# A layer with 16,384 single-neuron experts: chosen rows gathered and handled on VectorE, or every expert for every token on TensorE with a gate matrix

**Trace summary.** How to read it: one execution, slowest core, us unless ns; L and a number is a source line. 1 busy time by engine, 2 the same in 40 slices (tenths; PEclk the granted TensorE clock), 3 DMA queues, 4 the chain that set the end, 5 groups by cost and what they waited for, 6 DMA issues and landing times. The chain is left out here.

```text
span 4736.8 us, 31795 instructions
## 1 busy us (share of the span) xinstructions
PE 2004.4 (42%) x8760; PEld 1692.0 (36%) x8760; DVE 3778.6 (80%) x7049; ACT 643.0 (14%) x1480; POOL 2862.8 (60%) x2349
## 2 busy tenths in 40 slices
PE   3867365636311487364213775542215434310000
PEld 3746354525211476253213664442104433310000
DVE  0233988696999796978998887879998878799899
ACT  1211121110100221111011211100011111100000
POOL 0000067466776776557767675568767867688776
PEclk7768666858655758576656586676556666665555
DMA  5315299869987999799878998899879999999999
GB/s 131 127 57 167 60 209 228 207 199 334 351 316 273 334 367 384 252 329 358 318 282 318 336 394 293 295 360 327 304 257 377 389 360 350 370 351 319 379 410 364
DMA packets 529921, 1401.81 MB, mean 296 GB/s; under 512 B 47760, under 2 KB 223376, under 8 KB 528976
## 3 DMA queue, kind: packets, MB, share of 16 engines
q0 software_dynamic: 317856, 1149.91, 68.4%
q1 hardware_dynamic: 210656, 245.41, 16.4%
q10 hardware_dynamic: 1232, 4.46, 0.2%
HBM read 1379.68 MB, written 19.92 MB: 295 GB/s over the span
## 5 line engine op out<-in xcount | busy, mean ns | idle before, releaser
L523 POOL DMA_INDIRECT ring<-in_peer_u,idx x1152 | 1450.7, 1259 | 895.9 <-DVE hid L1444 567.0
L523 POOL DMA_INDIRECT ring<-in_peer_v,idx x1152 | 1393.8, 1210 | 539.6 <-issue 333.5
L1450 DVE SCALAR_TENSOR_TENSOR acc<-ring,wk,acc 128x1024 f32<-128x1024 f32 (+1 forms) x1152 | 1474.5, 1280 | 108.4 <-DMA ring<-in_peer_v,idx 94.4
L1444 DVE CUSTOM_DVE_ANT_0 ring<-ring,xt 128x1024 f32<-128x1024 f32 (+1 forms) x1152 | 1400.4, 1220 | 183.7 <-DMA ring<-in_peer_u,idx 109.8
L567 PE MATMUL PS<-xnT,wring 128*128 128x256 f32 (+2 forms) x3840 | 858.6, 392 | 941.2 <-ACT tmp L1045 792.3
L567 PEld LDWEIGHTS PS<-xnT,wring 128*128 128x128 f32 x3840 | 752.8, 221 | 1043.1 <-issue 884.4
L532 POOL DMA_DIRECT2D xt<-xn_scr x9 | 5.4, 602 | 422.1 <-DMA xn_scr<-tmp 422.1
L571 PE MATMUL PS<-wring,xnT 128*128 128x256 f32 (+1 forms) x864 | 218.2, 417 | 66.2 <-DMA wring<-in_w_in 66.2
L571 PEld LDWEIGHTS PS<-wring,xnT 128*128 128x128 f32 (+1 forms) x864 | 174.5, 205 | 108.7 <-DMA wring<-in_w_in 72.0
L571 PE MATMUL PS<-wring,M 128*128 128x256 f32 (+1 forms) x576 | 154.4, 435 | 108.4 <-DVE tmp L1351 77.7
L567 PE MATMUL PS<-Q,wring 128*128 128x256 f32 (+2 forms) x640 | 143.9, 384 | 103.2 <-DVE M L1165 54.8
(11 more groups left out here) (174 smaller groups left out, 2505.9 us busy)
## 6 DMA issues: line engine op xcount, KB each, us to landing
wring<-in_w_in SPq DMA_DIRECT2D x110, 1024.0 KB, 16.0
wring<-in_peer_query SPq DMA_DIRECT2D x40, 1024.0 KB, 12.6
wring<-in_w_out SPq DMA_DIRECT2D x20, 1024.0 KB, 16.9
ring<-in_peer_u,idx POOLq DMA_INDIRECT x1152, 6.8
ring<-in_peer_v,idx POOLq DMA_INDIRECT x1152, 6.7
bias<-rel_scr SPq DMA_DIRECT2D x80, 144.0 KB, 6.9
wring<-in_w_branch_a SPq DMA_DIRECT2D x10, 1024.0 KB, 19.6
wring<-in_w_branch_b SPq DMA_DIRECT2D x10, 1024.0 KB, 7.0
```

Source lines behind the costliest of these rows:

```text
L523: pool.indirect_dma_start(ring[0:rows, row_no % R, :], None, table, bass.IndirectOffsetOnAxis(ap=idx[0:rows, at:at + 1], axis=0))\
L1444: dve.tensor_tensor_reduce(row, row, xt[0:rows, s, :], 1.0, 0.0, ALU.mult, ALU.add, hid[0:rows, q % 2, k:k + 1]).then_inc(ring_used, 1)
L1450: dve.scalar_tensor_tensor(out=acc[0:rows, s, :], in0=row, scalar=wk[0:rows, q % 2, k:k + 1], in1=acc[0:rows, s, :], op0=ALU.mult, op1=ALU ...
```

**Timings so far.**

- time, median of 3: 4735.27 us
- profiled execution: time, span: 4738.52 us, 4736.8 us
- VectorE busy: 3778.6 us (80%)
- GpSimd busy: 2862.8 us (60%)
- TensorE busy: 2004.4 us (42%)
- ScalarE busy: 643.0 us (14%)
- mean granted TensorE clock: 0.654 of 2.4 GHz
- moved by DMA: 1401.81 MB, mean 296 GB/s

**Computes.**

```python
def peer(x, w_query, sub_keys, u_tab, v_tab):
    ...
    q = (xt @ w_query).reshape(n, PEER_HEADS, 2, PEER_HALF)
    s = jnp.einsum('nhpd,phkd->nhpk', q, sub_keys).astype(jnp.float32)
    sv, si = lax.top_k(s, PEER_TOPK)
    comb = (sv[:, :, 0, :, None] + sv[:, :, 1, None, :]).reshape(n, PEER_HEADS, PEER_TOPK * PEER_TOPK)
    cv, ci = lax.top_k(comb, PEER_TOPK)
    i1 = jnp.take_along_axis(si[:, :, 0], ci // PEER_TOPK, axis=-1)
    i2 = jnp.take_along_axis(si[:, :, 1], ci % PEER_TOPK, axis=-1)
    idx = i1 * N_KEYS + i2
    gate = jax.nn.softmax(cv, axis=-1)
    ...
    def block(args):
        xb, ib, gb = args
        hid = jax.nn.gelu(jnp.einsum('nd,nhkd->nhk', xb, u_tab[ib]).astype(jnp.float32), approximate=False)
        return jnp.einsum('nhk,nhkd->nd', (gb * hid).astype(v_tab.dtype), v_tab[ib])
```

**Patch.** The gathers go. Every expert is computed for every token: the unit of expert work is a block of 128 experts. Before the first group's experts, the `u` table is turned block by block by TensorE (kind T) and stored in DRAM. For each group, a block of the turned table times the tokens gives 128 experts by up to 256 tokens in one PSUM bank (kind H: eight products); ScalarE empties the bank with gelu into `wt`. A gate matrix in DRAM, zero where an expert wasn't chosen, multiplies `wt` on VectorE (kind M, four blocks at once). Then TensorE multiplies `wt` with the `v` table, 512 output columns at a time, adding up eight blocks in PSUM (kind V), and VectorE adds the result to `acc`. H and V use the same two PSUM banks. Both tables are read in full for each of the five groups. The gate matrix is made at the end of the mixing part: for each token VectorE makes two one-hot matrices (128 x 128), TensorE multiplies them, ScalarE copies four tokens' products, and for each 32 tokens 2 MB are stored with runs of 32 numbers in DRAM. The mixing stages keep their work; they are cut into more slices, attention and the recurrence are spread over them and use fewer PSUM banks, and several buffers share memory. The core of the diff:

```diff
+def dense_units(g):
+    if g < 0:
+        return [("T", b, 0, 0) for b in range(NKEY)]
+    units = [("X", 0, 0, 0)]
+    for c in range(NC + 1):
+        if c < NC:
+            for j in range(CK):
+                units.append(("H", c, j, 0))
+                if j == 5:
+                    units.append(("M", c, 0, 0))
+                if c == 0 and g > 0 and j in (1, 3, 5):
+                    units.append(("F", g - 1, j // 2, 0))
+                if c == 1 and j == 1:
+                    units.append(("M", 0, 1, 0))
+        if c >= 1:
+            for half in range(2):
+                for p in range(CK // 2):
+                    units.append(("V", c - 1, half, p))
+                    if 1 <= c < NC and half == 0 and p == 1:
+                        units.append(("M", c, 1, 0))
+    if g == NG - 1:
+        units += [("F", g, step, 0) for step in range(3)]
+    return units
+
...
+def interleave(mix, unit):
+
+    for g in range(-1, NG):
+        units = dense_units(g)
         costs = slices(g + 1) if g + 1 < NG else []
         steps = mix(g + 1) if g + 1 < NG else iter(())
         spent = at = 0
-        for u, now in enumerate(units):
-            unit(m, *now)
-            while at < len(costs) and spent < sum(costs) * (u + 1) / len(units):
-                rows = next(steps)
-                while rows is not None:
-                    for n in (1, 2):
-                        if u + n < len(units) and (units[u + n][1] is None or
-                                                   all(x[0] != units[u + n][1] for x in units[u:])):
-                            rows = meanwhile(m + n, *units[u + n], rows)
-                    rows = next(steps)
+        for n, u in enumerate(units):
+            while at < len(costs) and spent <= sum(costs) * n / len(units):
...
+    ut_scr = nc.dram_tensor("ut_scr", (NKEY, P, D), F32, kind="Internal").ap()
+    g_scr = [nc.dram_tensor(f"g_scr{g}", (NKEY, P, width(g)), F32, kind="Internal").ap() for g in range(NG)]
...
-            def gathers(m, *heads):
-
-                for n in range(TOPK * len(heads)):
-                    table, q, rows = heads[n % len(heads)]
-                    row_no = TOPK * m + n
-                    at = q * TOPK + n // len(heads)
-                    pool.wait_ge(ring_used, row_no + 1)
-                    pool.indirect_dma_start(
-                        ring[0:rows, row_no % R, :], None, table,
-                        bass.IndirectOffsetOnAxis(ap=idx[0:rows, at:at + 1], axis=0))\
-                        .then_inc(row_in[row_no % R], 16)
-
...
+            def store_turned(b):
+                pool.wait_ge(ut_cp_a, b + 1)
+                pool.wait_ge(ut_cp_d, b + 1)
+                pool.dma_start(ut_scr[b], utst[:, b % UST, :]).then_inc(ut_out[b % UST], 16)
...
+                    if kind == "H" and j % 4 == 0:
+                        hf, gc = j // 4, g * NC + c
+                        if c == 0:
+                            parts_stored(pool, parts_to[g + 1])
+                        if gc >= 1:
+                            pool.wait_ge(d_gated, 2 * (gc - 1) + hf + 1)
+                        b0 = c * CK + 4 * hf
+                        pool.dma_start(gb[:, hf, :, 0:width(g)], g_scr[g][b0:b0 + 4].rearrange("a p t -> p a t"))\
+                            .then_inc(gb_in[hf], 16)
+                    if n >= RS:
+                        pool.wait_ge(block_used, n - RS + 1)
+                    if kind == "T":
+                        pool.dma_start(ring[:, n % RS, :], u_tab[c * P:(c + 1) * P, :]).then_inc(block_in[n % RS], 16)
+                        if c >= 3:
+                            store_turned(c - 3)
+                        if c == NKEY - 1:
+                            for b in range(NKEY - 3, NKEY):
+                                store_turned(b)
+                            for r in range(UST):
+                                pool.wait_ge(ut_out[r], 16 * NKEY // UST)
+                    elif kind == "H":
+                        pool.dma_start(ring[:, n % RS, :], ut_scr[c * CK + j]).then_inc(block_in[n % RS], 16)
+                    else:
+                        b = c * CK + 2 * p
+                        pool.dma_start(ring[:, n % RS, :].rearrange("p (t d) -> p t d", t=2),
+                                       v_tab[b * P:(b + 2) * P, 512 * j:512 * (j + 1)]
+                                       .rearrange("(t p) d -> p t d", p=P)).then_inc(block_in[n % RS], 16)
...
+                def gate_quad(q):
+                    n = quad_no[q]
+                    pe.wait_ge(hot_made, n + 1)
+                    if n >= 2:
+                        pe.wait_ge(gq_copied, n - 1)
+                    for t in range(4):
+                        mm = pe.matmul(PS[:, 2 + n % 2, t * P:(t + 1) * P], hotB[:, n % 2, t, :], hotA[:, n % 2, t, :],
+                                       start=True, stop=True)
+                    mm.then_inc(gq_done, 1)
...
+            def unit(g, u):
+                kind, c, j, p = u
+                if (g, u) not in stream:
+                    return
+                n = stream[g, u]
+                pe.wait_ge(block_in[n % RS], 16 * (n // RS + 1))
+                slot = ring[:, n % RS, :]
+                if kind == "T":
+                    for half, copied, done in ((0, ut_cp_a, ut_tr), (1, ut_cp_d, block_used)):
+                        if c >= 1:
+                            pe.wait_ge(copied, c)
+                        for k in range(4):
+                            kk = 4 * half + k
+                            mm = pe.transpose(PS[:, 6 + half, k * P:(k + 1) * P], slot[:, kk * P:(kk + 1) * P],
+                                              ident[:, :])
+                        mm.then_inc(done, 1)
+                elif kind == "H":
+                    W = width(g)
+                    m = hidden[g, u]
+                    if c == 0 and j == 0:
+                        pe.wait_ge(xe_kept, g + 1)
+                    if g == 0 and c == 0 and j == 0:
+                        pe.wait_ge(ut_cp_a, NKEY)
+                        pe.wait_ge(ut_cp_d, NKEY)
+                    if m >= 2:
+                        pe.wait_ge(d_copied, m - 1)
+                    if j < 2 and c >= 2:
+                        pe.wait_ge(d_added, added_to(g, c - 2, 1) - (len(GROUPS[g]) - 1 - j if j == 0 else 0))
+                    if j < 2 and c < 2 and g >= 1:
+                        pe.wait_ge(d_added, added_to(g - 1, NC - 1, 1))
+                    for k in range(DK):
+                        mm = pe.matmul(PS[:, 6 + j % 2, 0:W], slot[:, k * P:(k + 1) * P], xe[:, k, 0:W],
+                                       start=(k == 0), stop=(k == DK - 1))
+                    mm.then_inc(block_used, 1)
+                else:
+                    tiles = GROUPS[g]
+                    if p == 0 and j == 0:
+                        pe.wait_ge(d_gated, 2 * (g * NC + c) + 2)
+                        pe.wait_ge(d_copied, g * NKEY + min(c + 2, NC) * CK)
+                        if c == NC - 1:
+                            pe.wait_ge(d_added, added_to(g, c - 1, 1))
+                    for t in range(2):
+                        for ti, (tid, rows, c0) in enumerate(tiles):
+                            if p == 0 and t == 0 and j == 1:
+                                pe.wait_ge(d_added, added_to(g, c, 0) - (len(tiles) - 1 - ti))
+                            mm = pe.matmul(PS[0:rows, 6 + ti, :], wt[:, c % 2, 2 * p + t, c0:c0 + rows],
+                                           slot[:, t * 512:(t + 1) * 512],
+                                           start=(p == 0 and t == 0), stop=(p == CK // 2 - 1 and t == 1),
+                                           skip_group_check=True)
+                    mm.then_inc(block_used, 1)
...
+                def keep_quad(q):
+                    _, ti, t = q
+                    n = quad_no[q]
+                    c0 = tiles[ti][2]
+                    first = t // TG * TG
+                    pn = part_no[g, ti, first]
+                    act.wait_ge(gq_done, n + 1)
+                    if t == first and pn >= 2:
+                        act.wait_ge(g_out[pn % 2], 16 * (pn // 2))
+                    act.activation(gst[:, pn % 2, :, t - first:t - first + 4].rearrange("p a t -> p t a"),
+                                   PS[:, 2 + n % 2, :].rearrange("p (t a) -> p t a", t=4), ACT.Copy).then_inc(gq_copied, 1)
+                    if t == first + TG - 4:
+                        act.wait_ge(gq_copied, n + 1)
+                        act.dma_start(g_scr[g].rearrange("a p t -> p a t")[:, :, c0 + first:c0 + first + TG],
+                                      gst[:, pn % 2]).then_inc(g_out[pn % 2], 16)
...
+            def unit(g, u):
+                kind, c, j, p = u
+                n = stream.get((g, u))
+                if kind == "T":
+                    act.wait_ge(ut_tr, c + 1)
+                    if c >= UST:
+                        act.wait_ge(ut_out[c % UST], 16 * (c // UST))
```

(135 more changed lines are left out.)

740 lines of the change are left out of this document (395 added, 345 removed).

**After the run.** Change in run time: +37.1%.

| | before | after |
|---|---|---|
| time, median | 4734.65 us (8 runs) | 6488.69 us (6483.82 to 6493.11, 8 runs) |
| ratio after to before | | 1.3707, 95% interval 1.3692 to 1.3722 |
| span of the profiled execution | 4736.8 us | 6485.1 us |
| TensorE busy, records | 2004.4 us, 8,760 | 5969.7 us, 26,835 |
| mean granted TensorE clock | 0.654 | 0.967 |

A forecast was written before the change was run, and what follows sets the result against it. The prediction took TensorE, which has to run every expert, to bound the kernel: 5,750 us of work plus 330 bank waits, 200 first mixing chain and 600 gate stores make 6,880 us. It forecast 6,850 us, between 6,150 and 7,650 us.

The forecast's parts named there:

- the direction: Whole kernel: predicted slower with chance 0.96, faster 0.03, within 0.3% 0.01.
- TensorE's need: TensorE, whole kernel: new products, turning and old work need some 5,750 us even with no gap, at 0.85 ns per column.
- The output products: TensorE, `wt` times the `v` table: 1.18 million columns, two records a product, put at 2,000 us.
- The old work: TensorE's work from before the change: 2004.4 us busy at a mixed clock, put at about 1,400 us at the full clock.
- The hidden products: TensorE, turned `u` blocks times tokens: 1.11 million columns, two records a product, put at 1,890 us.
- the gate products: TensorE, one-hot products making the gate matrix: 139 thousand columns, put at 460 us together with turning the table.
- The turning of the `u` table: TensorE, before the first group's experts: 131 thousand columns, put at 460 us together with the products for the gate matrix.
- The gate stores: End of each mixing part: 34 stores of 128-byte runs at 60 ns, 2.1 ms in all, 600 us on the path.
- The handovers of the two shared banks: Expert chunks: TensorE waits about three times for ScalarE or VectorE to empty banks, 4 us a chunk, 330 us.
- The start: First group's mixing chain: still bound by latency, put at 200 us of gaps.
- The sum: Whole kernel: 5,750 + 330 + 200 + 600 = 6,880 us, forecast as 6,850 us.
- The way to a faster kernel that the prediction named: Long product streams cost half per column and stores hide: TensorE about 3,600 us, kernel near 4,500 us; faster 0.03.

**Why the direction was right and the forecast 360 us too high.**

**The main cause.** The change trades work on chosen experts for work on all of them. Before, VectorE bounded the kernel, busy 3778.6 of 4736.8 us, and TensorE was busy 2004.4. After, TensorE is busy 5969.7 of 6485.1 us, which alone is 1,233 us more than the whole kernel before; the freed time of VectorE (1942.3 us busy) buys nothing. Two kernels, each run once, show that the expert products set the time: with half of the products of the tokens with the `u` table left out it was 5720.09 us (769 us less, TensorE's busy time 876 us less), with half of the products with the `v` table left out 5539.06 us (950 us less, busy time 997 us less). What makes them dear is float32: with the two products reading only the upper half of each number, as bfloat16, and columns, blocks and transfers unchanged, the kernel took 4483.69 us in one execution, 2,005 us less.

**TensorE's need, about 5,750 us at the full clock: right within 4%.** It was a count of columns at 0.85 ns, from stretches of the trace before in which TensorE was never idle (217 ns for 256 columns, two records a product). Sustained after the change the same record takes 218 ns. Measured busy time is 5,970 us. The trace shows where the 220 us between them lie, every instant counted once. The output products took 2,087 us instead of 2,000; 75 of the 87 us lie in the first group, the only one whose tiles have 64 and 128 tokens in turn: its 1,024 output records took 509 ns each, those of the second group 435. The old work (projections, attention, recurrence) took 1,526 us instead of 1,400; 330 of the 1,526 us lie in the first 840 us of the span, at a mean granted clock of 0.80. The hidden products add 37 us and the gate products 23. The turning of the `u` table gives back some 50: it was counted with two records a transposition and has one.

**The gate stores, 600 us on the path: wrong, and the largest error.** The step that failed took 60 ns for a run of 128 bytes, from a load of 2,048 runs of 512 bytes that landed in 10.2 us at the start of the kernel. A landing time holds more than its runs: a load of only 4 KB took 2.2 us to land in the same kernel. How much of the 10.2 us was the runs is not shown. A store of 16,384 runs of 128 bytes landed in 18.7 us at the median: over 16 DMA engines some 18 ns a run, latency included. At that median the 34 stores together are 636 us of landing time and not 2.1 ms, most of it beside a busy TensorE. With the same bytes stored in runs of 16 KB (8.0 us to land) the kernel took 6428.64 us, so all that the short runs cost is 60 us: about 31 us before the first group's experts and 30 us before the four others'.

**What the stores do instead: an order.** GpSimd waits for the last gate store before it issues loads of the turned table that don't need it, and TensorE waits for those loads. TensorE stood still for 19.3, 19.7, 19.1 and 16.4 us before the experts of the last four groups, and still for 11.6, 11.9, 12.1 and 9.3 us with the long runs. At the first and the last of these its tokens were ready 17 and 14 us before it went on, so most of each gap is a wait for the blocks. The prediction had no term for it.

**The handovers of the two shared banks, 330 us: mis-sized.** Hidden and output products write the same two PSUM banks, which ScalarE and VectorE have to empty in between. These waits were put at three and 4 us for each of 80 chunks of eight blocks (which is 320 us; the sum has 330). The trace has 48.0 us (output products waiting for VectorE's adds), 36.2 us (hidden products waiting for the adds) and 30.1 us (output products waiting for gelu): 114 us, with the longest single waits 1.5, 0.9 and 4.2 us. In the last group, with no mixing work beside it, there are 46 such waits and 34 us in 16 chunks: three waits a chunk, as predicted, but 2.1 us and not 4. In the other groups it is 80 us in 64 chunks, 1.3 us each, since slices of the mixing stages stand between and keep TensorE at work.

**The start, 200 us: too low.** This was the idle time of the first group's mixing chain. TensorE is idle for 286 of the first 840 us. With the turning of the table left out the kernel took 6333.09 us and the first expert product started 156 us earlier, but some 700 us at the start with 278 us idle remained. So the turning doesn't hide in the gaps of the first group's chain, it adds 156 us to it. Its products were in the 5,750 us, so that this is no error of the sum; the 86 us of idle time are.

**The sum.** The profiled span divides into 5,970 us busy, 286 us idle at the start, 114 us of handovers, 78 us of waits for blocks after the start, and 37 us of other waits: 6,485 us. Against the sum of 6,880 us (the forecast was rounded down to 6,850) the busy time is 220 us more, the start 86 us more and the other waits 37 us more, the handovers 216 us less and the stores 522 us less. That the time lies within 6,150 to 7,650 us is owed to the busy time, which is nine tenths of it; that it lies only 360 us below the forecast is in part luck: its errors were 738 us one way and 343 us the other, and they cancelled in part.

**The way to a faster kernel that the prediction named, half the price per column in long streams and 4,500 us: didn't happen,** since the price is the same in long streams as in bursts (80 records in a row took 218 ns each). With bfloat16 reads, at about a quarter of the price for 256 columns, the kernel took 4,484 us, near what had been named for half. TensorE's idle time rose by about 570 us there. The last group shows one reason: with no mixing work beside it, it runs at the pace of its block loads, with the DMA engines full at 367 GB/s, and the granted clock is 0.51, the 1.2 GHz level.

**Gelu block by block: nothing to gain or lose here.** With a plain copy in its place ScalarE was busy 264 us less and the kernel took 6483.46 us, ratio 1.3696 (1.3659 to 1.3733) against 1.3707 (1.3692 to 1.3722). So ScalarE's work is hidden behind TensorE's at this size.

**What to carry to other kernels.**

Before work moves to TensorE, count its columns and multiply by the price per column that the present trace shows in a stretch without idle time; where that product alone exceeds the present time, no overlap can save the change. Take the price of a transfer from a row of the same kind and direction: a price of 60 ns, taken from one load at the kernel's start, overstated that of a short run in a store more than three times. Read the sum of TensorE's busy time from the engine's own line and not from its groups, since they overlap (6,191 us in all groups here, 5,970 us in the engine's line). In a program with one issuing engine, a wait for late data belongs in front of the load that needs it, not in front of the loads that don't; what that would give here was not run.

**What was not expected of the hardware.**

A gather-bound kernel at a mean granted clock of 0.654 and a product-bound one at 0.967 have the same price per column wherever the granted clock is 1.0. After the start, TensorE at 97% busy for 5,110 us kept a granted clock of 0.99; the long load didn't lower it. A store of 2 MB in 16,384 runs of 128 bytes took 18.7 us to land, only 2.3 times as long as in runs of 16 KB (8.0 us). Weights of 64 and of 128 columns in turn are dearer: eight output records took 4.19 us in the first group, whose tiles have 64 and 128 tokens, and 3.60 us in the others; the cause is not shown. And bfloat16 operands read as every second 16-bit number of float32 data took the short time: eight products of 192 columns 0.84 us, against 2.82 us for the same eight in float32.
